# Seven half-size products for the branches' output products in the merge stage

### Which function is being tuned?

```python
# x: (4, 2048, 2048); w_a_out, w_b_out: (1024, 2048); w_mix_out: (2048, 2048)
y_a = (u_b * conv) @ w_a_out                         # branch A, 1024 channels in
y_b = gla_out @ w_b_out                              # branch B, 1024 channels in
mix = sigmoid(h @ w_gate_a) * y_a + sigmoid(h @ w_gate_b) * y_b
x = x + rms_norm(mix @ w_mix_out, g_post_mix)
x = x + rms_norm((silu(h2 @ w_ff_gate) * (h2 @ w_ff_up)) @ w_ff_down, g_post_ffn)
```

### What does the change do?

The y products of a round become two more `seven`s, one for each branch, so the stage is 32 of them in the order gate A, gate B, y A, y B. Those of y have four matmuls a product. Their operand sums (five a branch, each of 128x2048) are made once, those of branch B during the convolution. A block of y is multiplied with its gate by VectorE; the add of the two branches goes from VectorE to GpSimd. ScalarE copies three products of each y pair. The mixer's first weights take the place of the last gate weights, in two parts, the second mixer weights a place behind the ring, and the first up weights are placed anew.

```diff
-MIX_AT = 193792 - RING_LO
+PAST = 193792 - RING_LO
...
+MERGE = ("ga", "gb", "ya", "yb")
...
+    sizes += [(("mix", 0, part), 8192) for part in range(2)]
+    sizes += [(("mix", c), 16384) for c in (1, 2, 3)]
     sizes += [(("ffu", c), 8192) for c in range(4)]
     sizes += [(("ffs", n), 8192) for n in range(PAIRS)]
     sizes += [(("fd", c, part), 11264) for c in range(4) for part in range(4)]
     sizes += [(("ple", s, a), (b - a) * 1024) for s in range(4) for a, b in PLE_PARTS[s]]
+    placed = {("mix", 0, 0): 0, ("mix", 0, 1): 8192, ("mix", 1): PAST, ("mix", 2): 16384, ("mix", 3): 0,
+              ("ffu", 0): PAST, ("ffu", 1): PAST + 8192, ("ffu", 2): 16384, ("ffu", 3): 24576}
...
+    def branch(tokens, sums):
+
+        blocks = [[tokens[:, 4 * k:4 * k + 4, halves(t)] for t in range(2)] for k in range(2)]
+        hs = {name: at(lo, 4096, BF16, "p (k t) -> p k t", k=4) for name, lo in zip(("11+22", "21+22", "11+12"), sums)}
+        hs["21-11"], hs["12-22"] = blocks[1][0], blocks[0][1]
+        return hs, blocks
+
     in_ring = [RING_LO + 24576 + 2048 * j for j in range(6)]
-    gates = stage("g", hT, (60160, 62208, 64256, 66304), in_ring, 0, (75008, 177408, 185600))
+    gates = stage("g", hT, (60160, 62208, 64256, 66304), in_ring[:5], 0, (75008, 177408, 185600))
+    branches = {"ya": branch(ua, (206080, 83200, 156928)), "yb": branch(ubT, (193792, 197888, 201984))}
+    yslots = [at(lo, 1024, BF16, "p (k c) -> p k c", k=4) for lo in (in_ring[5], in_ring[5] + 1024, 210176, 211200, 72448, 73472, 42240)]
...
+    def own(st, n):
+
+        return MERGE[n % 4] if st.tag == "g" and n % 4 >= 2 else None
+
+    def tokens_of(st, n):
+
+        y = own(st, n)
+        return (*branches[y], y) if y else (st.hs, st.blocks, st.tag)
 
     def weight_blocks(st, n):
-        wt = weights(load_of(st, n)).rearrange("p (c k m) -> p c k m", c=2, k=16)
-        return [[wt[:, c, 8 * k:8 * k + 8, :] for k in range(2)] for c in range(2)]
-
-    def slot_of(st, n, m):
-        return st.slots[(5 * n + m) % len(st.slots)]
+        wt, y = weights(load_of(st, n)), own(st, n)
+        if y:
+            wt = wt.rearrange("p (y c k m) -> p y c k m", y=2, c=2, k=8)[:, n % 4 - 2]
+        else:
+            wt = wt.rearrange("p (c k m) -> p c k m", c=2, k=16)
+        half = 4 if y else 8
+        return [[wt[:, c, half * k:half * k + half, :] for k in range(2)] for c in range(2)]
+
+    def sum_slot(st, n, m):
+
+        if st.tag == "u":
+            slots, turn = st.slots, [(k, j) for k in range(PAIRS) for j in range(5)]
+        else:
+            slots = yslots if own(st, n) else st.slots
+            turn = [(k, j) for k in range(32) if (k % 4 >= 2) == (n % 4 >= 2) for j in range(5)]
+        i = turn.index((n, m))
+        return slots[i % len(slots)], (turn[i - len(slots)] if i >= len(slots) else None), i
...
         def product(st, n, name, out, lhs, rhs, start):
-            group(out[:, :], [(lhs[:, k, :], rhs[:, k, :]) for k in range(8)], st.tag, n, name, start=start, stop=True, again=not start)
+            group(out[:, :], [(lhs[:, k, :], rhs[:, k, :]) for k in range(lhs.shape[1])], st.tag, n, name, start=start, stop=True, again=not start)
...
-        for gp in range(8):
-            seven(gates, 2 * gp)
-            seven(gates, 2 * gp + 1)
-            wt = weights(("y", gp)).rearrange("p (y c k m) -> p y c k m", y=2, c=2, k=8)
-            w.wait_ge(*loaded(("y", gp)))
-            for j in range(4):
-                n, ts = gp * 4 + j, halves(j % 2)
-                bk = fill(every, ("ya", n), gmul, "a", n)
-                w.wait_ge(uav, 15)
-                group(bk[:, :], [(wt[:, 0, j // 2, k, :], ua[:, k, ts]) for k in range(8)], "ya", n)
-                bk = fill(every, ("yb", n), gmul, "b", n)
-                for t in range(16):
-                    w.wait_ge(ubTe, t)
-                group(bk[:, :], [(wt[:, 1, j // 2, k, :], ubT[:, k, ts]) for k in range(8)], "yb", n)
+            product(st, n, "M6", bk, ws[4], hs["11+12"], True)
+
+
+        for n in range(32):
+            seven(gates, n)
...
-            w.wait_ge(*loaded(("mix", cbk)))
+            for name in [("mix", cbk)] if cbk else [("mix", 0, 0), ("mix", 0, 1)]:
+                w.wait_ge(*loaded(name))
             w.wait_ge(mixe, 30 + i // 4)
...
+        def merged(n, c):
+
+            if own(gates, n):
+                w.wait_ge(gmul, n, c)
+            else:
+                w.wait_ge(sig, n, c)
+
         w.wait_ge(uav, 15)
-        for n in range(16):
+        for n in range(32):
             if n >= 2:
                 w.wait_ge(comb, "g", n - 2, "C11")
             copy_out(gates, n, "M4", "b", gates.p4[n % 2])
-            if n % 2 == 1:
+            if n % 4 in (1, 2):
                 w.wait_ge(comb, "g", n - 1, "C22")
                 merge_gate(n - 1, "22", gates.p1)
             if n >= 1:
-                w.wait_ge(sig, n - 1, "11")
+                merged(n - 1, "11")
             copy_out(gates, n, "M5", "c", gates.p5)
             if n >= 1:
-                w.wait_ge(sig, n - 1, "22")
+                merged(n - 1, "22")
             copy_out(gates, n, "M1", "a", gates.p1)
-            w.wait_ge(mm, "g", n, "M2")
-            merge_gate(n, "21", bank("g", n, "b")[:, :])
-            w.wait_ge(mm, "g", n, "M3")
-            merge_gate(n, "12", bank("g", n, "c")[:, :])
-            w.wait_ge(comb, "g", n, "C11")
-            merge_gate(n, "11", gates.p5)
-            if n % 2 == 1:
-                w.wait_ge(comb, "g", n, "C22")
-                merge_gate(n, "22", gates.p1)
+            if n % 4 < 2:
+                w.wait_ge(mm, "g", n, "M2")
+                merge_gate(n, "21", bank("g", n, "b")[:, :])
+                w.wait_ge(mm, "g", n, "M3")
+                merge_gate(n, "12", bank("g", n, "c")[:, :])
+                w.wait_ge(comb, "g", n, "C11")
+                merge_gate(n, "11", gates.p5)
...
+                if n == 8:
+                    for t in range(16):
+                        w.wait_ge(ubTe, t)
+                if 8 <= n <= 10:
+                    half_sum(*tokens_of(gates, 3), {8: "11+22", 9: "21+22", 10: "11+12"}[n])
+                if n == 10:
+                    for name in ("21-11", "12-22"):
+                        w.wait_ge(hsum, "yb", {"21-11": "21+22", "12-22": "11+12"}[name])
+                        half_sum(*tokens_of(gates, 3), name)
...
+        def merge_mul(n, c, src):
+
+            g = (sga, sgc)[n % 4 - 2][c]
+            w.wait_ge(sig, n - 2, c)
+            v.tensor_tensor(out=g, in0=src, in1=g, op=ALU.mult).then_inc(gmul.sem, gmul.up(n, c))
+
         w.wait_ge(mm, "B", 15)
         w.wait_ge(hsum, "g", "11+12")
-        half_sum(gates, "12-22")
-        for gp in range(8):
-            for n in (2 * gp, 2 * gp + 1):
-                if n % 2 == 0:
-                    for m in range(3):
-                        weight_sum(gates, n + 1, m)
-                w.wait_ge(mm, "g", n, "M3")
+        half_sum(*tokens_of(gates, 0), "12-22")
+        for n in range(32):
+
+            early, mid, late, last = {0: ([(n + 1, m) for m in range(3)], [(n + 1, 3)], [(n + 1, 4)], []),
+                                      1: ([(n + 1, m) for m in range(4)], [(n + 1, 4)], [(n + 2, 0)], [(n + 2, 1)]),
+                                      2: ([(n + 1, 2)], [], [(n + 1, 3)], [(n + 1, 4)]),
+                                      3: ([], [], [(n + 1, m) for m in range(2)], [(n + 1, m) for m in range(2, 5)])}[n % 4]
+            y = own(gates, n)
+            for k, m in early:
+                weight_sum(gates, k, m)
+            if n == 0:
+                for i in range(16):
+                    w.wait_ge(uav, i)
+                for name in ("11+22", "21+22", "11+12"):
+                    half_sum(*tokens_of(gates, 2), name)
+            if y:
+                w.wait_ge(mm, "g", n, "M2")
+                merge_mul(n, "21", bank("g", n, "b")[:, :])
+            w.wait_ge(mm, "g", n, "M3")
+            if y:
+                merge_mul(n, "12", bank("g", n, "c")[:, :])
+            else:
                 w.wait_ge(sig, n, "12")
-                rest(gates, n)
-                if n % 2 == 0:
-                    weight_sum(gates, n + 1, 3)
-                block_11(gates, n)
-                if n % 2 == 0:
-                    weight_sum(gates, n + 1, 4)
-                block_22(gates, n)
-            for j, c in enumerate(BLOCKS):
-                n = gp * 4 + j
-                for which, src, g in (("a", "ya", sga[c]), ("b", "yb", sgc[c])):
-                    w.wait_ge(mm, src, n)
-                    w.wait_ge(sig, 2 * gp + (which == "b"), c)
-                    v.tensor_tensor(out=g, in0=bank(src, n)[:, :], in1=g, op=ALU.mult).then_inc(gmul.sem, gmul.up(which, n))
-                w.wait_ge(gmul, "b", n)
-                v.tensor_tensor(out=mixT[:, n // 2, halves(n % 2)], in0=sga[c], in1=sgc[c], op=ALU.add).then_inc(mixe.sem, mixe.up(n))
-                if gp < 7:
```

(154 more changed lines are left out.)

2 lines of the change are left out of this document (1 added, 1 removed).

### Where does the old version spend its time?

One profiled execution on the slowest core, in us unless ns is written; L12 is line 12 of the kernel. 1 busy time (PEld: TensorE's weight loads), 2 busy tenths in 40 slices (PEclk: granted clock), 3 DMA queues, 4 the chain that ended last, 5 costly groups with the idle time before them and its releaser, 6 DMA issues.

```text
span 1949.9 us, 27185 instructions; the slowest of 8 cores (1943.3 to 1949.9 us)
## 1 busy us (share of the span) xinstructions
PE 1886.4 (97%) x9616; PEld 896.6 (46%) x9616; DVE 922.8 (47%) x1424; ACT 578.1 (30%) x1158; POOL 304.9 (16%) x305
## 2 busy tenths in 40 slices
PE   5999999999999999999999999999999999998896
PEld 3644455544444444444444444444444444444342
DVE  5736666534555456316565556556551101115416
ACT  4644545200212221125512222222220101005645
POOL 0010112000112211100022222223221000000233
PEclk9999999999999999999999999999999999999998
DMA  9840222742645574767565546536538455468154
GB/s 241 223 69 1 44 44 39 114 76 33 94 79 87 87 114 83 130 123 195 162 108 87 93 71 114 87 65 108 87 66 131 78 86 80 75 130 180 31 98 173
DMA packets 49936, 194.30 MB, mean 100 GB/s; under 512 B 3435, under 2 KB 4843, under 8 KB 43788
## 3 DMA queue, kind: packets, MB, share of 16 engines
q0 software_dynamic: 38816, 137.44, 43.7%
q1 hardware_dynamic: 10988, 55.13, 8.9%
HBM read 313.20 MB, written 16.78 MB: 169 GB/s over the span
## 4 chain that ended last, share of the span: by engine, by line
PE 91%; DMA 5%; DVE 1%; issue 1%; ACT 1%; DVEq 0%; SPq 0%; ACTq 0%; POOLq 0%
PE bank L383 90%; DMA arena<-xp 2%; DMA arena<-x 1%; PE bank L389 1%; DMA arena<-w_ple 1%; DMA arena<-w_fd 1%; DVE arena L1068 1%; ACT arena L738 0%; DVE arena L1466 0%; DVE arena L1096 0%; DVE arena L1109 0%; DVEq L1716 0%; ACT arena L893 0%; DVE arena L1323 0%; ACT arena L1010 0%
## 5 line engine op out<-in xcount | busy, mean ns | idle before, releaser
L383 PE MATMUL bank<-arena 128*128 128x512 bf16 (+2 forms) x8896 | 1853.1, 369 | 24.9 <-DVE arena L1068 11.9
L383 PEld LDWEIGHTS bank<-arena 128*128 128x128 bf16 (+1 forms) x8896 | 850.3, 98 | 994.7 <-issue 51.2
L1141 DVE TENSOR_TENSOR arena<-arena 128x1024 bf16<-128x1024 bf16 x280 | 191.7, 706 | 71.9 <-PE bank L383 48.9
L843 ACT ACTIVATE arena<-bank 128x512 f32<-128x512 f32 x168 | 100.2, 596 | 354.3 <-PE bank L383 347.9
L879 ACT ACTIVATE arena<-bank 128x512 bf16<-128x512 f32 x64 | 38.1, 595 | 351.8 <-DVE arena L1428 267.1
L1428 DVE TENSOR_TENSOR arena<-bank,arena 128x512 f32<-128x512 f32 x32 | 22.1, 691 | 251.9 <-PE bank L383 251.7
L1663 POOL TENSOR_TENSOR arena<-arena 128x512 f32<-128x512 f32 x56 | 71.9, 1285 | 310.1 <-ACT arena L843 310.0
L1265 DVE TENSOR_TENSOR arena<-bank,arena 128x512 f32<-128x512 f32 x56 | 38.5, 687 | 155.1 <-ACT arena L849 87.0
L1068 DVE TENSOR_TENSOR arena<-bank,arena 128x1024 bf16<-128x1024 bf16 x64 | 74.9, 1215 | 13.3 <-PE bank L389 13.3
L1666 POOL TENSOR_TENSOR arena<-arena 128x512 f32<-128x512 f32 x56 | 71.3, 1274 | 26.7 <-ACT arena L843 25.2
L389 PE MATMUL bank<-arena 128*128 128x128 bf16 x656 | 50.3, 226 | 21.3 <-DVE arena L1096 18.9
(11 more groups left out here) (118 smaller groups left out, 1041.0 us busy)
## 6 DMA issues: line engine op xcount, KB each, us to landing
arena<-w_ffu POOLq DMA_DIRECT2D x44, 1024.0 KB, 9.9
arena<-w_gate POOLq DMA_DIRECT2D x24, 1024.0 KB, 9.8
arena<-w_fd POOLq DMA_DIRECT2D x16, 1408.0 KB, 13.5
arena<-x SPq DMA_DIRECT2D x16, 1024.0 KB, 19.9
arena<-w_conv POOLq DMA_DIRECT2D x8, 1536.0 KB, 13.9
arena<-xp SPq DMA_DIRECT2D x8, 1024.0 KB, 16.2
arena<-w_mix POOLq DMA_DIRECT2D x4, 2048.0 KB, 23.1
x1s<-arena SPq DMA_DIRECT2D x8, 1024.0 KB, 6.2
```

Source lines behind the costliest of these rows:

```text
L383: ins = pe.matmul(out, lhsT=l, rhs=r, start=(start and j == 0), stop=(stop and j == len(pairs) - 1), skip_group_check=again)
L843: a.activation(out=out, in_=bank(st.tag, n, key)[:, :], func=AF.Copy).then_inc(prod.sem, prod.up(st.tag, n, name))
L1141: v.tensor_tensor(out=slot_of(st, n, m), in0=x, in1=y, op=op).then_inc(wsum.sem, wsum.up(st.tag, n, m))
```

### How long did it take before?

| what | us |
|---|---|
| median of 3 runs | 1951.1 (1951.02 to 1952.62) |
| the profiled execution | 1951.39 |
| its span on the slowest core (core 2) | 1949.9 |
| TensorE matmul busy | 1886.4 (97%) |
| VectorE busy | 922.8 (47%) |
| ScalarE busy | 578.1 (30%) |
| GpSimd busy | 304.9 (16%) |
| copy of one 128x512 product on ScalarE (L843) | 0.596 |
| weight sum of one 128x1024 block on VectorE (L1141) | 0.706 |
| load of w_mix, 2048 KB, from issue to landing | 23.1 |

### What was predicted before the run?

TensorE was taken to bound the stage. Terms: -13.8 us of matmuls + 18.4 of stalls in the rounds + 6.7 before the mixer = +11.3 us, so 1962 us, range 1952 to 1968.

### Did it help?

The kernel now needs 1.9% more time.

The kernel after took 1989.0 us (median of 4 runs) against 1951.5 us for the kernel before: 1.0191 times as long, 95% interval 1.0176 to 1.0205, 37.5 us slower.

What follows compares the result with a forecast made beforehand.

Steps and rivals of the forecast that it cites:

- 64 matmuls fewer: Over eight rounds of the merge stage, 64 y matmuls a round become 56, saving 13.8 us.
- stalls of 18.4 us in the rounds: TensorE's waits around the y pairs: 2.5 us in each of seven rounds and 0.9 us in the last.
- 6.7 us before the mixer: At the stage's end, GpSimd's three adds after the last 11 gate delay the mixer by 6.7 us.
- the spacing of VectorE's operations: In the y pairs, VectorE operations follow 0.60 us apart, or 0.80 us where one needs the last.
- The wait before M7 of the second y pair: ScalarE's M1 copy lets TensorE start M7 at 11.2 instead of 10.35 us, 0.9 us lost.
- The wait before M5 of the next gate: The next gate's first weight sum is ready near 16.3 us, M4 ends at 14.7: 1.6 us lost.
- the forecast's own terms: Before the mixer: last 11 gate at 15.6 us, three GpSimd adds of 1.26 us, last matmul at 13.0 us.
- The second mixer weights: At the stage's end, this load, asked for only after GpSimd's adds, should just arrive; no time was added.

### Why was the prediction wrong?

**Direction right, size wrong.** 1962 us was predicted, 11 us over the kernel before; 1989 us was measured, 37.5 over. What was forecast: 64 matmuls fewer (-13.8 us), stalls of 18.4 us in the rounds and 6.7 us before the mixer. In what follows a pair is one `seven`, whose products TensorE does in the order M4, M5, M1, M2, M3, M7, M6, and a gate product is VectorE's product of a block of y with its gate.

**The step that failed** is the spacing of VectorE's operations, "0.60 us from one operation to the next, 0.80 us where it needs the last", with a GpSimd sum of 1.26 us. The rows behind it are operations with an input in PSUM, from a stage in which the two engines seldom ran at once; it was then used for operations with both inputs in SBUF beside GpSimd's sums. In the changed kernel a weight sum of 128x1024 took 1.22 us on average (0.69 before), a gate product with both inputs in SBUF 1.00 us, and one of them 1.66 us beside a GpSimd sum of 1.26. The prediction counted the adds moved to GpSimd only at the end of the stage; inside the rounds they ran beside the next gate's weight sums, which then took 1.75 us each. The trace of the kernel before had the price, behind the merge stage: four of its 280 weight sums, at 998 to 1002 and 1338 to 1341 us, beside GpSimd's sums, took 1.75 us, where the median was 0.68.

**Term by term.** The wait before M7 of the second y pair was put at 0.9 us and was 1.85 (1.70 and 0.15 to refill the stream), because of that stretched gate product. The wait before M5 of the next gate was put at 1.6 us and was 1.56. The wait before M2 of that gate was not forecast and cost 1.56. So a round lost 5.0 us and not 2.5: 17.6 us in seven rounds, and in the last, which has only the wait before M7, 1.0 us. The first round lost 4.0 us, which was left out: VectorE puts three block sums of branch A (3.5 us) ahead of the first gate's remainders (what is left of its block sums), and TensorE then waited 2.1 us, with a stretch of low clock behind it. The gap before the mixer was forecast as 6.7 us and was 6.9, 7.0 with the refill; the forecast's own terms give 15.6 + 3 x 1.26 - 13.0 = 6.4. The low clock behind it cost 1.6 us more and was not forecast. The second mixer weights caused no wait, as forecast. 1962.4 + 17.6 + 1.0 + 4.0 + 0.3 + 1.6 = 1986.9 us; of the rest, about 1.5 us is another stretch at a granted clock of 0.83 at 1000 to 1010 us.

**The main cause of the loss.** A y pair keeps TensorE busy for only 6.0 us, but its copies, block sums and gate products are as large as those of a gate pair with 12.1 us. In the two y pairs of a round VectorE falls behind, and the weight sums that TensorE needs next stand behind that tail in its queue: each round took 41.26 us instead of 37.99, although its matmuls went from 37.96 to 36.24. Moving three of these weight sums to a stretch where VectorE was idle, with no other change, brought the kernel from 1989.0 to 1972.5 us. The second cause is the collision of GpSimd's sums with VectorE's operations: with the adds back on VectorE, that is with more work on the engine that is behind, it took 1976.0 us and the weight sums fell from 1217 to 790 ns. The two meet in the wait before M2, which either edit took away; the wait before M5 is the order alone, and in the wait before M7 the stretch of the gate product is 1.0 of 1.85 us, as read from the trace (no run took that stretch away). By this reading the stretched operations make about half of the 5.0 us a round and the order the other half, the half that was forecast. Moving the same adds to a later time on GpSimd took away the same wait before M2, but delayed the sigmoids: 1982.6 us. The shared buffers alone are not the cause: with buffers of its own for the second y pair a round was only 0.45 us shorter, as two waits for weight sums took the place of the one for the copy. These shares overlap and may not be added. With buffers and early sums together 33 us less were expected and 22 came, since the y pair's own small sums were then late. The new places of the mixer weights are no cause: alone in the kernel before they took 1952.6 against 1951.7 us.

**What stays open.** Whether the change can win at all is not known. The best variant, with buffers and early sums together, stays 0.8% slower than the kernel before; in it the 6.9 us before the mixer, the waits of the first round and 1.8 us a round remain, against 13.8 us saved. The early sums and the adds on VectorE were not tried together.

### What carries over to other kernels?

Halving a matmul group does not halve what hangs on it: before a product is split into seven, set the tail of one split (copies, sums, gate products, in the order of each engine's queue) against TensorE's time for it, not against the average load, which was 31.7 of 41.3 us here and looked harmless. Price an operation that is moved to another engine by what it then runs beside: four adds a round taken off VectorE stretched its other work by as much as they cost there (29.4 against 27.4 us in the stage). Put operand sums where their engine is idle, well ahead of the product, and look at the end of the stage, where nothing hides the chain.

### What did the runs show of the hardware?

VectorE operations with two inputs in SBUF and GpSimd sums slow each other. In the merge stage a 128x1024 bfloat16 sum took 0.68 us alone and up to 1.76 beside them; GpSimd's 128x512 add took 1.26 us at best and 1.71 in the median; VectorE operations with an input in PSUM stayed at 0.67 to 0.69 us, beside a GpSimd sum or not. The Trainium skill, in SBUF — State Buffer, section SBUF: two separate sides, calls the port pair that both engines share "an exclusive lock, not a bandwidth split", taken by a VectorE operation in a two-port mode, or with two SBUF inputs when the GpSimd operation reads SBUF, and by GpSimd's. The trace agrees: the gate product that started 0.16 us into a GpSimd sum ended 0.56 us after it. Over a longer overlap the two took turns, one for one: VectorE's weight sums started at 598.57, 600.24, 601.91 and 603.59 us and GpSimd's sums at 598.06, 599.73 and 601.40, 1.67 us apart on both, and when GpSimd had stopped VectorE's came 0.60 us apart again. One of each so took 1.67 us, a little less than 0.60 + 1.22 = 1.82 for the two alone (two adds of GpSimd at the end of the stage started 1.22 us apart); spans on GpSimd are rough.

After a gap of 6.88 us TensorE's granted clock was 0.50 (1.2 GHz) and stayed so for about 3 us of matmuls, 1.6 us lost on top of the gap. A shorter gap did not always have that price. In the kernel before a gap of 2.31 us at 930 us was followed by a low clock (0.57 over four us) and one of 2.38 us at 965 us was not (1.00); in the kernel after the same two gaps, at 965 and 1000 us, were both followed by a low clock (0.66 over five us, 0.55 over 3.5 us). So the second gap cost about 1.5 us in one profile and nothing in the other.
